# First attention: the top-k mask is added to the position bias on GpSimd instead of to the logits by identity matmuls

### Which function is being tuned?

```python
score = jnp.where(visible[None], score, -jnp.inf)
_, sel = lax.top_k(score, n_top)
...
logits = jnp.einsum("btngd,btknd->btngk", qg, k_sel).astype(jnp.float32) * (B_HEAD_DIM ** -0.5)
bias = rel_table[_rel_bucket(sel_pos - q_pos[None, :, None])].astype(jnp.float32)
...
logits = jnp.where(sel_ok[:, :, None, None, :], logits + bias, NEG_INF)
probs = jax.nn.softmax(logits, axis=-1).astype(v.dtype)
out = jnp.einsum("btngk,btknd->btngd", probs, v_sel)
```

### What was edited?

GpSimd adds the mask MB of a query tile to the bias EB of each of the 24 units 8 to 31 (tiles 1 to 3), into a ring EBM of four units; VectorE reads EBM in place of EB for them. The mask matmuls of these units go; those of the sample tile stay. GpSimd does the additions of units 8 to 15 in between the last four weight chunks that it splits there, two ahead of each chunk, and those of units 16 to 31 behind them. An addition into a slot of the ring that was used waits until VectorE has read it.

```diff
+        EBM = at("EBM", [P, 4, 512], F32, S_AT)
...
+            def masked_bias(u):
+
+                j, n, t = UNITS[u]
+                nq, nk, b0 = QTILES[j][1], QTILES[j][3], BIAS_OFF[j]
+                pool.wait_ge(mb_ready, j)
+                if u >= 12:
+                    pool.wait_ge(lg_ready, u - 3)
+                pool.tensor_tensor(EBM[:, u % 4, 0:nk], EB[:, 4 * n + t, b0:b0 + nk], MB[0:nq, MB_OFF[j]:MB_OFF[j] + nk],
+                                   ALU.add).then_inc(bias_masked, 1)
+
+            def low_and_masks(c):
+                pool.wait_ge(eb_ready, 1)
+                for i in range(4):
+                    masked_bias(8 + 2 * i)
+                    masked_bias(9 + 2 * i)
+                    lo(c + i, COLS[c + i], (c + i) % 2, c + i in IN_HALVES)
+                for u in range(16, 32):
+                    masked_bias(u)
+
             c = 0
             while c < N_CHUNKS:
+                if c == C0["mv0"] + 6:
+                    low_and_masks(c)
+                    c += 4
+                    continue
                 halved = c in IN_HALVES
-                stop = min(x for x in (C0["odd"], C0["out_odd"], N_CHUNKS) if x > c)
+                stop = min(x for x in (C0["mv0"] + 6, C0["odd"], C0["out_odd"], N_CHUNKS) if x > c)
...
                             ins = pe.matmul(PSB[r, (2 * p + n) % 4, 0:nk], QT[half, t_, q0:q0 + nq], KTT[half, k0:k0 + nk],
-                                      start=True, stop=j == 0)
-                        if j == 0:
+                                      start=True, stop=j < 4)
+                        if j < 4:
                             ins.then_inc(qk_done, 1)
-                    if j:
+                    if j == 4:
                         pe.wait_ge(mb_ready, j)
                         mask = MB[0:nq, MB_OFF[j]:MB_OFF[j] + nk]
-                    for n in range(2 if j else 0):
+                    for n in range(2 if j == 4 else 0):
...
-            link(dve.memset(EB[0:64, :, 448:512], NEG))
+            dve.memset(EB[0:64, :, 448:512], NEG).then_inc(eb_ready, 1)
+            dve.wait_ge(eb_ready, 1)
...
+                        elif j:
+                            bias = EBM[:, u % 4, 0:nk]
+                            dve.wait_ge(bias_masked, u - 7)
                         dve.wait_ge(qk_done, u + 1)
```

More of the change, by code:

```diff
@@ L315, in build @@
         mb_ready, yc_ready, yh_even, yl_even = sem("mb_ready"), sem("yc_ready"), sem("yh_even"), sem("yl_even")
+        eb_ready, bias_masked = sem("eb_ready"), sem("bias_masked")
         qk_done, lg_ready, exp_done, p_ready = sem("qk_done"), sem("lg_ready"), sem("exp_done"), sem("p_ready")
```

### What does the profiler show before the change?

The page is one execution under the profiler, slowest core; times in us unless marked ns, Lnnn a source line. Parts: engine busy times, 40 slices in busy tenths (PEclk is TensorE's granted clock), DMA queues, the critical chain, the costliest instruction groups (busy, mean ns, idle before and its releaser), DMA issues.

```text
span 1586.5 us, 30727 instructions
## 1 busy us (share of the span) xinstructions
PE 1568.0 (99%) x11884; PEld 1492.3 (94%) x11886; DVE 976.5 (62%) x1394; ACT 623.3 (39%) x923; POOL 637.4 (40%) x305
## 2 busy tenths in 40 slices
PE   8999999999999999999999999999999999999999
PEld 7889848997999999999999998999799999999999
DVE  7799885764665564555657878766466553055530
ACT  6332474334443332333335675434434332133321
POOL 4345522330434343343435667532143434334342
PEclk9999999999999999999999999999999999999999
DMA  5342421240322232222323333224022222222222
GB/s 203 133 146 95 134 74 41 94 173 14 106 94 79 93 99 76 91 79 93 98 80 100 113 104 117 98 93 160 21 87 89 82 98 92 76 93 79 97 92 94
DMA packets 42390, 153.86 MB, mean 97 GB/s; under 512 B 5632, under 2 KB 6656, under 8 KB 41032
## 3 DMA queue, kind: packets, MB, share of 16 engines
q1 hardware_dynamic: 42312, 152.75, 28.9%
HBM read 145.53 MB, written 9.30 MB: 98 GB/s over the span
## 4 chain that ended last, share of the span: by engine, by line
PE 85%; DVE 6%; issue 3%; POOL 3%; ACT 2%; DMA 0%; POOLq 0%; SPq 0%; ACTq 0%; DVEq 0%
PE PS L963 75%; POOL WLO L471 3%; PE AX L1294 2%; PE AX L963 2%; PE PS L1262 1%; DVE SC L1535 1%; PE AX L1187 1%; PE PS L1200 1%; PE PS L1300 0%; DVE XL L1475 0%; PE AX L1030 0%; PE AX L1220 0%; DVE RSTD L1435 0%; PE AX L1162 0%; PE AX L1262 0%
## 5 line engine op out<-in xcount | busy, mean ns | idle before, releaser
L471 POOL TENSOR_TENSOR WLO<-WRAW,WHI 128x1024 fp32r<-128x1024 f32 (+3 forms) x301 | 637.2, 2126 | 933.7 <-ACT WHI L502 933.6
L502 ACT ACTIVATE WHI<-WRAW 128x1024 fp32r<-128x1024 f32 (+3 forms) x301 | 268.8, 913 | 602.7 <-PE PS L963 571.4
L963 PE MATMUL PS<-XH,WHI 128*128 128x272 f32 (+1 forms) x2128 | 444.3, 290 | 3.4 <-DVE XL L1475 2.6
L963 PE MATMUL PS<-XH,WLO 128*128 128x272 f32 (+1 forms) x2128 | 440.1, 288 | 0.0
L963 PE MATMUL PS<-XL,WHI 128*128 128x272 f32 (+1 forms) x2128 | 437.7, 287 | 0.0
L963 PEld LDWEIGHTS PS<-XH,WHI 128*128 128x128 f32 x2128 | 337.4, 188 | 11.3 <-POOL WLO L471 5.8
L963 PEld LDWEIGHTS PS<-XL,WHI 128*128 128x128 f32 x2128 | 337.1, 188 | 0.0
L963 PEld LDWEIGHTS PS<-XH,WLO 128*128 128x128 f32 x2128 | 335.2, 188 | 0.0
L963 PE MATMUL PS<-HH,WHI 128*128 128x272 f32 x1216 | 253.9, 290 | 0.1
L963 PE MATMUL PS<-HL,WHI 128*128 128x272 f32 x1216 | 251.1, 287 | 0.0
L963 PE MATMUL PS<-HH,WLO 128*128 128x272 f32 x1216 | 251.0, 287 | 0.0
(11 more groups left out here) (285 smaller groups left out, 1755.1 us busy)
## 6 DMA issues: line engine op xcount, KB each, us to landing
WRAW<-in_w_in_even SPq DMA_DIRECT2D x29, 512.0 KB, 3.3
WRAW<-in_w_up0a SPq DMA_DIRECT2D x22, 512.0 KB, 3.2
WRAW<-in_w_up0b SPq DMA_DIRECT2D x22, 512.0 KB, 3.2
WRAW<-in_w_up1a SPq DMA_DIRECT2D x22, 512.0 KB, 3.2
WRAW<-in_w_up1b SPq DMA_DIRECT2D x22, 512.0 KB, 3.2
WRAW<-in_w_mv SPq DMA_DIRECT2D x16, 512.0 KB, 3.3
WRAW<-in_w_xq SPq DMA_DIRECT2D x16, 512.0 KB, 3.3
WRAW<-in_w_xo SPq DMA_DIRECT2D x16, 512.0 KB, 3.3
```

What stands on the lines that cost most here:

```text
L471: pool.tensor_tensor(WLO[parity][:, first:last], WRAW[parity][:, first:last], WHIf[parity][:, first:last], ALU.subtract).then_inc(lo_done, ...
L502: act.activation(WHI[parity][:, first:last], WRAW[parity][:, first:last], ACT.Copy).then_inc(hi_done, 2 // len(cuts))
L963: ins = pe.matmul(dst, w, x, start=first, stop=last)
```

### How fast was the old version?

| what | us |
|---|---|
| median of three executions | 1588.78 (1587.42 to 1590.53) |
| span of the profiled execution | 1586.5 |
| TensorE busy | 1568.0 (99%) |
| TensorE weight loads | 1492.3 (94%) |
| VectorE busy | 976.5 (62%) |
| ScalarE busy | 623.3 (39%) |
| GpSimd busy | 637.4 (40%) |

### What did the forecast say?

The prediction took TensorE and VectorE as full by turns in the first attention, and TensorE as bound by weights products after it. 12 us lost less 2.5 gained, 9.5 us on 1588.8, gave 1598 us, range 1587 to 1603.

### Did it help?

New time over old: 1.0055, so slower.

The changed kernel takes 1596.89 us (median of five, 1596.16 to 1597.49) against 1587.42 us of the kernel before beside it: a ratio of 1.0055, 95% interval [1.0044, 1.0067], which is 8.7 us more (7.0 to 10.6; the ratio is of the means, the two medians lie 9.5 us apart). The profiled execution took 1596.8 us with a span of 1595.0 us. GpSimd's busy time rose from 637.4 to 659.0 us and VectorE's from 976.5 to 983.2 us.

A forecast was written before the change was run, and what follows sets the result against it.

The forecast's parts named there:

- 12 us lost to GpSimd's additions: First attention: 10.5 to 11.5 us from held VectorE multiplications, with 1 us more for additions that come late.
- 2.5 us gained by the mask matmuls taken off TensorE: First attention: 24 mask matmuls save 5.2 us by the chain; about 2.5 us credited, where TensorE ends last.
- VectorE's multiplications wait for the end of a running GpSimd addition: First attention: multiplying logits by the reciprocal, 0.35 us alone, waits until the running GpSimd instruction ends; 1.88 us seen.
- How a pair is held: First attention: an addition costs a pair's first multiplication 0.2 to 0.5 us, its second 0.7 to 0.9, about 1.2 together.
- eight or nine pairs at 1.2 us: Pairs from 203 to 234 us whose delay VectorE cannot hide, counted as 10.5 to 11.5 us.
- nearly full from 226 to 240 us: First attention, after 226 us: TensorE and VectorE both nearly full.
- Late additions: First attention: additions that come late behind the weight subtractions cost 1 us more.
- The way to the other side that it named: First attention: additions meet unheld PSUM reads and top-k steps, some 4 us of matmuls leave the path: 1585 us; faster 0.12.

### Why was the prediction right in its sum and wrong in its terms?

The forecast was 1598 us, made of 12 us lost to GpSimd's additions and 2.5 us gained by the mask matmuls taken off TensorE; 1596.89 us was measured, 8.7 us over the kernel before.

**The main cause, as forecast: VectorE's multiplications wait for the end of a running GpSimd addition.** The multiplication of the probabilities by the reciprocal of their row sum, 0.42 us alone at 384 columns, took 0.80 and 1.13 us in a pair that met two additions, and each ended just behind one. Summed over the attention, VectorE's multiplications and mask writes lasted 24.8 us instead of 17.9, and the attention 73.3 us instead of 64.2; 4.8 of the 6.9 us are in multiplications 384 and 512 columns wide, during which GpSimd was idle before and did nothing but additions after. With each addition cut from up to 512 to 32 columns, in the same places with the same waits, the kernel took 1589.6 us; without any, 1588.4 us; with full additions that VectorE never awaits, 1594.9 us. So the length of the additions makes the loss. The Trainium skill, "SBUF — State Buffer", section "Who interferes with whom", states that VectorE in a two-port mode, which a tensor_scalar can enter, and GpSimd contend for a shared port pair, which the first to issue holds for its whole instruction while the other fully blocks. By that rule a held multiplication should end shortly behind the addition, and the trace agrees (additions end near 234.4 and at 235.57 us, the multiplications at 234.57 and 235.80); no run here shows the ports themselves.

**How a pair is held: as forecast in kind, the second of the pair less.** The forecast was 0.2 to 0.5 us for the first multiplication of a pair and 0.7 to 0.9 us for the second. The four 384-wide pairs show 0 to 0.51 us for the first and 0.47 to 0.71 us for the second over the 0.42 us, 0.93 us a pair instead of 1.2.

**How many pairs pay: too many were counted.** The forecast counted eight or nine pairs at 1.2 us as 10.5 to 11.5 us; its own factors give 9.6 to 10.8 us, and 6.9 us is what VectorE's instructions gained. The 256-wide pairs, up to about 220 us, had been held before by the weight subtractions of GpSimd (676 ns on average before, 706 after). The four 384-wide pairs pay 3.7 us, and one 512-wide pair pays 1.1 us. The mask that VectorE writes at 208 us pays 1.3 us, but to a weight subtraction that it now meets, not to an addition. The rest, 0.7 us, is in the 128- and 256-wide multiplications. The forecast also took VectorE for nearly full from 226 to 240 us; it was busy for 11.23 of 14 us there before.

**What the mask matmuls give back: nothing measurable instead of 2.5 us.** That was the step of the sum that failed outright. Without the matmuls and without the additions the kernel took 1588.4 us, a ratio of 1.0000 [0.9990, 1.0009]. TensorE was ahead by the matmuls, and waited for VectorE instead (1.73 us ahead of the values of tile 0, 0.94, 0.96 and 0.62 us ahead of transpositions, 2.1 us more than before at these places), since VectorE was busy for 13.37 of 14 us of the stretch and passes every unit twice. With the matmuls put back beside the additions the kernel took 1598.57 us, 1.7 us more than without them, but within overlapping intervals, so a small gain beside the additions is not excluded. In the trace of the changed kernel only VectorE's wait for the last prompt units' logits is shorter, 2.21 us instead of 2.45.

**Late additions: half of what was allowed.** One microsecond was allowed for additions that come late behind the weight subtractions. VectorE waited 1.81 and 0.20 us for the first two, where it had waited 1.46 us for masked logits before: 0.55 us.

**Not forecast: TensorE's clock, 1.9 us.** In three stretches of the attention the granted clock averaged 0.81, 0.94 and 0.92 instead of 1.00. It stayed at 1.00 there without the additions and with 32-column ones, and fell with full additions that VectorE never awaits, so it follows from the holding, which makes TensorE wait. Two waits of VectorE for logits, 0.75 and 0.19 us, are new, and its wait for the last values is 0.94 us longer. Filler matmuls that kept the clock at 1.00 took these 1.9 us away; but VectorE's held instructions came out 1.0 us longer in that run, and it took 1595.83 us, 1.06 us less than 1596.89, with overlapping intervals.

So the 9.1 us by which the attention grew are 6.9 us of longer VectorE instructions, 0.55 us of late additions and 1.9 us of waits where the clock fell, less 0.24 us. The forecast reached the sum partly by luck: it counted the holding too high, and a credit that did not come and a clock that it did not foresee made up for it. The way to the other side that it named, that the additions fall beside VectorE's reads of PSUM and its top-k steps, was right in that these are not held (384-wide reads 556 ns against 555 before, the 512-wide maximum search 682 against 680), but the multiplications met the additions all the same.

### What carries over to other kernels?

Before work moves to an idle GpSimd, look at what VectorE does at that time: read from the trace whether its instructions that go from SBUF to SBUF end where a GpSimd instruction ends. Half a microsecond a pair saved on TensorE was worth nothing measurable here, where the engine behind it was full, and instructions on the idle engine made that full engine's instructions longer. What counted was how much of a GpSimd instruction was left when such a VectorE instruction began, not GpSimd's busy share: the last three 512-wide pairs, which began after the additions were done, paid nothing.

### What did the runs show of the hardware that was not expected?

TensorE's granted clock fell, though no single wait of TensorE in the attention of the kernel after was longer than 1.73 us: after waits of 1.07 and 1.73 us with 0.90 us of work between them, four logits records took 1.65 us instead of 0.92. The kernel without additions had the same wait of 1.73 us in that place, but not the one ahead of it, and kept 1.00.

A GpSimd addition with one bf16 operand was no slower than an fp32 subtraction of the same width: 1.23 us against 1.28 us at 512 columns in the attention.

VectorE's reads of PSUM, which also read the bias from SBUF, were not held: the 384-wide ones that began at 217.38 and 217.86 us, while GpSimd added without a break from 214.88 to 220.30 us, took 0.56 and 0.55 us, and the one at 221.12 us with GpSimd idle 0.56 us.
